# A modulation vector computed with multiply-adds and small matmuls in place of fused dot products

## The chip, the core and the metric

The kernel runs on one core of a Trainium2 chip. The metric is the device time of one execution of the whole program in microseconds. Before the change three executions took 1603.62, 1607.83 and 1608.82 us, a median of 1607.83 us. The profile is of the execution that took 1608.82 us.

The engines are named as in the profile: PE is TensorE (matrix multiplications; PEld is its loading of the stationary operand, the "weights" of the array), DVE is VectorE, ACT is ScalarE, POOL is GpSimd, and SP issues most of the DMA transfers. Each engine works through its own queue in order and waits on semaphores that others raise.

## The reference

The program is a stack of three transformer blocks on 256 tokens of width 1024 in float32: a first block with a feed-forward network, a token mixer and a second feed-forward network, and then a second part with neighbourhood attention, a third feed-forward network, latent attention and a mixture of experts. The second part is modulated by a condition vector `c` of 1024 numbers, and only this computation is changed:

```python
def second_block(x, c, w_ada, b_ada, ...):
    c_act = jax.nn.silu(c)                       # (1, 1024)
    for i in range(DEPTH_2):                     # 2 layers
        mod = c_act @ w_ada[i] + b_ada[i]        # w_ada[i] is (1024, 6144)
        sh_a, sc_a, g_a, sh_f, sc_f, g_f = jnp.split(mod, 6, axis=-1)
        h = _modulate(x, sh_a, sc_a)             # rmsnorm(x) * (1 + scale) + shift
        ...
```

So for each of two layers one vector of 1024 is multiplied by a matrix of 1024 x 6144, 48 MB of weights in all. The feed-forward networks have the form

```python
def swiglu_ffn(x, w_in, w_out):                  # w_in (1024, 5632), w_out (2816, 1024)
    gate, up = jnp.split(x @ w_in, 2, axis=-1)
    return (jax.nn.silu(gate) * up) @ w_out
```

## The kernel before

**A feed-forward stage.** `ffn` runs three times (ffn1, ffn2, ffn3; line numbers are of the kernel before). The hidden width of 2816 is cut into 11 units of 256. A unit j has three weight chunks of 1 MB: gate, up and down. A float32 product is made of three faster ones (`product`, lines 302 to 304): each weight chunk `raw` is split by ScalarE into a rounded high part `whi` (`high`, line 265) and by VectorE into the rest `wlo` (`low`, line 269), and high x high, high x low and low x high are summed in PSUM, TensorE's accumulators. The activations are split in the same way. There are three chunk buffers, A, B and C, taken in turn.

**The order on the engines.** Each engine has an order written out by hand. TensorE's unit is `pe_unit`: the gate product of unit j (48 matmuls that stream 256 columns), the down product of unit j-1 (24 that stream 512 columns), the up product of unit j (48 of 256 columns). VectorE's unit is `dve_unit`: the SwiGLU product of unit j-1 (`v_mult`, line 671) and the low half of its result (`v_hlo`, line 663), then the splits of the up chunk and of the next gate chunk, then the first part of the modulation, the split of the down chunk, and the rest of the modulation. ScalarE has the high half of the product (line 651), three splits and the silu of the gate (line 658). The first and the last unit are written out apart in `pe_ffn` and `dve_ffn`. The SwiGLU product of a unit stands on VectorE behind the modulation of that unit, and the down product of TensorE waits for its low half.

**The modulation.** The 12288 outputs of the two layers are cut into 32 pieces of 384, spread over the units of the three stages: 11, 11 and 10. One transfer of 1.5 MB (`sp_ada`, line 645) brings a piece to `ada_raw`. The weights lie transposed: each of the 128 partitions holds three outputs' rows of 1024 weights. The condition vector is broadcast to all partitions by a 512 KB transfer (line 1086), ScalarE applies silu to it (line 1091), and VectorE forms each output with one fused instruction that multiplies 1024 weights by `cact` and adds them up (`v_ada`, line 686), three per piece, each followed by a short read of the accumulator. The sum lands in a column of `modsum`. `s_ada` then frees `ada_raw` for the next transfer. `take_mod` adds the bias once a layer's pieces are there.

**The small matmuls read below.** In the expert stage at the end of the kernel `p_keys` has, once for each of 8 experts, two 128x128 transposes (line 2374) and two plain float32 matmuls with 128x128 weights and one moving column (line 2376), between split products that stream 512 columns.

## Time and profile before

| | |
|---|---|
| median of 3 executions | 1607.83 us (1603.62 to 1608.82) |
| profiled execution | 1608.82 us, of which the span of the profile is 1606.9 us |
| mean granted clock of TensorE | 0.986 |
| busy, share of the span | TensorE 97%, its weight loads 83%, VectorE 73%, ScalarE 54%, GpSimd 7% |
| chain that ended last | TensorE 90%, VectorE 5%, ScalarE 3% |
| feed-forward stages, about | 14 to 203 us, 410 to 599 us, 762 to 950 us |
| DMA | 386.80 MB, 241 GB/s on average |

A row of a timeline has the start and the duration of an instruction or of some alike, its engine and line, what it writes and reads, and in brackets how long its engine had been idle and what released it. The recorded duration of a matmul is from its entry to its end, and matmuls overlap, so what one costs TensorE is the distance between two starts. Weight loads (PEld) run beside matmuls. A plain float32 matmul is recorded as two passes.

### The profile page before, as it was taken

To read this page: it belongs to the slowest core of one execution; us is meant where nothing else is said; L and a number is where in the kernel's file an instruction comes from. 1 tells how busy PE (TensorE), PEld (TensorE's weight loads), DVE (VectorE), ACT (ScalarE), POOL (GpSimd) and SP (SyncE) were. 2 spreads that over 40 slices of the span, in tenths; PEclk is the share of its full clock that TensorE was granted. 3 is DMA by queue.
4 is the path that set the end of the run, shared out by engine and by line. 5 is a ranking of instruction groups with operands and counts; after the bars stand their busy time and mean duration, and the time that the engine had idled before them with its cause. 6 is when DMAs were issued, how large, how long until landed. Compare 5 with 4: busy or idle time off the path is not lost.

```text
span 1606.9 us, 24289 instructions
## 1 busy us (share of the span) xinstructions
PE 1553.6 (97%) x10100; PEld 1339.7 (83%) x10100; DVE 1167.8 (73%) x1364; ACT 866.2 (54%) x1009; POOL 116.6 (7%) x138
## 2 busy tenths in 40 slices
PE   7999999989999999998999999999999999999998
PEld 7999989877999989856999986578888888888886
DVE  5767769755667676455776653668888988997997
ACT  6343466442543354344434442457777677777775
POOL 0100013210000000061000001700000000000000
PEclk9999999989999999999999999999999999999999
DMA  8877733212688764504777750039998998998993
GB/s 343 316 291 273 255 114 132 73 56 82 278 331 300 298 235 163 178 1 174 300 269 295 271 188 1 1 106 371 340 368 311 368 359 306 370 337 322 370 342 140
DMA packets 52063, 386.80 MB, mean 241 GB/s; under 512 B 5904, under 2 KB 6240, under 8 KB 8048
## 3 DMA queue, kind: packets, MB, share of 16 engines
q1 hardware_dynamic: 50544, 376.68, 63.1%
q0 software_dynamic: 1408, 8.54, 1.4%
q8 instruction: 82, 1.34, 0.3%
q14 instruction: 29, 0.24, 0.0%
HBM read 384.15 MB, written 1.05 MB: 240 GB/s over the span
## 4 chain that ended last, share of the span: by engine, by line
PE 90%; DVE 5%; ACT 3%; issue 1%; DMA 1%; POOL 1%; DVEq 0%; ACTq 0%
PE bank L302 25%; PE bank L304 24%; PE bank L303 24%; PE bank L1285 4%; PE bank L1860 2%; PE bank L1819 1%; PE bank L1850 1%; PE bank L2022 1%; PE bank L1982 1%; PE bank L2329 1%; PE bank L543 1%; PE bank L2363 1%; DVE sb_wlo L269 1%; ACT sb_whi L265 1%; PE bank L2032 0%
## 5 line engine op out<-in xcount | busy, mean ns | idle before, releaser
L269 DVE TENSOR_TENSOR sb_wlo<-sb_raw,sb_whi 128x2048 fp32r<-128x2048 f32 x137 | 313.8, 2292 | 181.6 <-ACT sb_whi L265 181.4
L302 PE MATMUL bank<-sb_xhi,sb_whi 128*128 128x256 f32 x1344 | 382.7, 285 | 4.0 <-DVE sb_xlo L585 2.0
L303 PE MATMUL bank<-sb_xlo,sb_whi 128*128 128x256 f32 x1344 | 380.6, 283 | 0.0
L304 PE MATMUL bank<-sb_xhi,sb_wlo 128*128 128x256 f32 x1344 | 380.5, 283 | 0.0
L265 ACT ACTIVATE sb_whi<-sb_raw 128x2048 fp32r<-128x2048 f32 x137 | 261.4, 1909 | 160.2 <-PE bank L304 156.4
L302 PEld LDWEIGHTS bank<-sb_xhi,sb_whi 128*128 128x128 f32 x1344 | 258.1, 192 | 8.4 <-issue 4.6
L303 PEld LDWEIGHTS bank<-sb_xlo,sb_whi 128*128 128x128 f32 x1344 | 258.3, 192 | 1.2
L304 PEld LDWEIGHTS bank<-sb_xhi,sb_wlo 128*128 128x128 f32 x1344 | 258.2, 192 | 0.0
L2293 DVE TENSOR_TENSOR sb_wlo<-sb_raw,sb_whi 128x2048 fp32r<-128x2048 f32 x84 | 190.8, 2284 | 12.6 <-ACT sb_whi L2287 12.0
L302 PE MATMUL bank<-sb_whi,sb_slots_hi 128*128 128x512 f32 x448 | 181.3, 405 | 0.0
L304 PE MATMUL bank<-sb_whi,sb_slots_lo 128*128 128x512 f32 x448 | 175.9, 393 | 0.0
L303 PE MATMUL bank<-sb_wlo,sb_slots_hi 128*128 128x512 f32 x448 | 175.4, 391 | 0.0
L2287 ACT ACTIVATE sb_whi<-sb_raw 128x2048 fp32r<-128x2048 f32 x84 | 161.0, 1918 | 25.2 <-PE bank L304 24.8
L302 PE MATMUL bank<-sb_whi,sb_hhi 128*128 128x512 f32 x368 | 144.3, 392 | 0.2 <-DVE sb_hlo L663 0.2
L303 PE MATMUL bank<-sb_wlo,sb_hhi 128*128 128x512 f32 x368 | 143.7, 391 | 0.0
L304 PE MATMUL bank<-sb_whi,sb_hlo 128*128 128x512 f32 x368 | 143.7, 390 | 0.0
L686 DVE CUSTOM_DVE_ANT_0 sb_ada_raw<-sb_ada_raw,sb_cact 128x1024 f32<-128x1024 f32 x96 | 114.4, 1219 | 9.4 <-DMA sb_ada_raw<-in_ada 9.4
L304 PEld LDWEIGHTS bank<-sb_whi,sb_slots_lo 128*128 128x128 f32 x448 | 84.1, 188 | 19.3
L303 PEld LDWEIGHTS bank<-sb_wlo,sb_slots_hi 128*128 128x128 f32 x448 | 84.4, 188 | 15.9
L302 PEld LDWEIGHTS bank<-sb_whi,sb_slots_hi 128*128 128x128 f32 x448 | 84.2, 188 | 15.6
L304 PEld LDWEIGHTS bank<-sb_whi,sb_hlo 128*128 128x128 f32 x368 | 69.1, 188 | 15.3
L302 PEld LDWEIGHTS bank<-sb_whi,sb_hhi 128*128 128x128 f32 x368 | 69.1, 188 | 14.8 <-issue 0.4
(460 smaller groups left out, 2439.2 us busy)
## 6 DMA issues: line engine op xcount, KB each, us to landing
sb_raw<-in_ffn SPq DMA_DIRECT2D x98, 1024.0 KB, 5.4
sb_raw<-in_moe SPq DMA_DIRECT2D x86, 1024.0 KB, 6.5
sb_ada_raw<-in_ada SPq DMA_DIRECT2D x32, 1536.0 KB, 8.6
sb_cst<-in_moe SPq DMA_DIRECT2D x28, 1024.0 KB, 6.6
sb_xn<-in_moe SPq DMA_DIRECT2D x27, 1024.0 KB, 6.8
sb_ada_raw<-in_moe SPq DMA_DIRECT2D x27, 1024.0 KB, 7.0
sb_raw<-in_w_in SPq DMA_DIRECT2D x13, 1024.0 KB, 4.8
sb_raw<-in_na_qk SPq DMA_DIRECT2D x8, 1024.0 KB, 4.9
```

The costliest lines, as they stand in the source:

```text
L265: e.activation(whi[s][:, :], raw[s][:, :], ACT.Copy).then_inc(s_hi[s], 1)
L269: e.tensor_tensor(wlo[s][:, :], raw[s][:, :], whi[s][:, :], ALU.subtract).then_inc(s_lo[s], 1)
L302: e.matmul(dst, wh, xh, start=first, stop=False, skip_group_check=skip)
L303: e.matmul(dst, wh, xl, start=False, stop=False, skip_group_check=skip)
L304: return e.matmul(dst, wl, xh, start=False, stop=last, skip_group_check=skip)
L543: l = e.matmul(tile(k)[:, b * P:(b + 1) * P], x[:, b, k * P:(k + 1) * P] if src is None else src[:, b * D + k * P:b * D + (k + 1) * P], di ...
L686: l = e.tensor_tensor_reduce(ada_raw[:, i, :], ada_raw[:, i, :], cact[:, :], 1.0, 0.0, ALU.mult, ALU.add, modsum[:, at:at + 1])
L1285: return pe.step(lambda e: e.matmul(o, l, r, start=start, stop=stop), *after)
L1819: m = pe.step(lambda e, q=q: e.matmul(bk[:, q * T:(q + 1) * T], *scores(i, q), start=mask is None, stop=True), *m_ready(i), m_sread.get(i ...
L1860: m = pe.step(lambda e, kb=kb: e.matmul(bk[hp:hp + HD, 0:T], values(i, kb), pt[i % 2][:, kb, :], start=kb == 0, stop=kb == NB - 1), m_trea ...
L2287: e.activation(highs[c % 4][:, :], ring[(c - 2) % NR], ACT.Copy).then_inc(m_hi, 1)
L2293: e.tensor_tensor(lows[c % 4][:, :], ring[(c - 2) % NR], highs[c % 4][:, :], ALU.subtract).then_inc(m_lo, 1)
```

## The change

The same vector is computed the other way round. The weights are no longer transposed: a piece of 384 outputs has the 1024 inputs on partitions, 8 rows of 384 per partition, in the same 12 KB. The condition vector comes as 8 columns with the small vectors (`c_2` in `VECTORS`), its own broadcast transfer goes, and silu works on 128x8. VectorE forms a partial sum `ada_acc` of 128x384: one multiply by a per-partition scalar and seven multiply-adds that each read the accumulator before them, ordered by a new semaphore `s_chain`; four instructions stand where the first two sums were, four where the third was. What is left is a sum over the 128 partitions, and TensorE makes it (`p_ada`): three float32 matmuls with a 128x128 part of `ada_acc` as weights and one column of ones moving, into three columns of PSUM bank 7, which nothing else uses meanwhile. `p_ada` of unit j-1 stands after the gate product of unit j and ahead of the down product of unit j-1. It waits for the eighth VectorE instruction (`s_ada`), and VectorE waits for it (`s_adr`) before it writes `ada_acc` again. The transfer of the next piece still waits for `s_ada` only. `take_mod` reads bank 7 in place of `modsum`.

```diff
@@ ffn @@
-            def v_ada(e, j, tiles):
+            def v_ada(e, j, ks):

                 g = ada_first + j
-                if 0 in tiles:
+                if 0 in ks:
                     e.wait_ge(s_ada_raw, 16 * g + 16)
-                    if g == 0:
-                        e.wait_ge(s_cact, 1)
-                for i in tiles:
-                    at = g * ADA_T + i
-                    l = e.tensor_tensor_reduce(ada_raw[:, i, :], ada_raw[:, i, :], cact[:, :], 1.0, 0.0, ALU.mult, ALU.add,
-                                               modsum[:, at:at + 1])
-                    if i == ADA_T - 1:
-                        l.then_inc(s_ada, 1)
+                    if g:
+                        e.wait_ge(s_adr, g)
+                for k in ks:
+                    if k == 0:
+                        l = e.tensor_scalar(ada_acc[:, :], ada_raw[:, 0, :], cact[:, 0:1], None, ALU.mult)
+                    else:
+                        e.wait_ge(s_chain, g * (KT - 1) + k)
+                        l = e.scalar_tensor_tensor(ada_acc[:, :], ada_raw[:, k, :], cact[:, k:k + 1], ada_acc[:, :],
+                                                   ALU.mult, ALU.add)
+                    l.then_inc(s_ada if k == KT - 1 else s_chain, 1)
+
+            def p_ada(e, j):
+
+                g = ada_first + j
+                e.wait_ge(s_ada, g + 1)
+                for i in range(ADA_W // P):
+                    at = g * (ADA_W // P) + i
+                    l = e.matmul(MODP[:, at:at + 1], ada_acc[:, i * P:(i + 1) * P], ones[:, 0:1], start=True, stop=True)
+                l.then_inc(s_adr, 1)
...
@@ dve_unit @@
                 if has_ada(j):
-                    v_ada(e, j, (0, 1))
+                    v_ada(e, j, range(4))
                 low(e, C_, b0[C_] + j)
                 if has_ada(j):
-                    v_ada(e, j, (2,))
+                    v_ada(e, j, range(4, KT))

             def pe_unit(e, j):
                 p_in(e, j, A_, GATE, s_silu)
+                if has_ada(j - 1):
+                    p_ada(e, j - 1)
                 p_down(e, j - 1, C_, b0[C_] + j - 1)
                 p_in(e, j, B_, UP, s_mult)
...
@@ pe_ffn @@
                 p_in(e, n - 1, A_, GATE, s_silu)
+                if has_ada(n - 2):
+                    p_ada(e, n - 2)
                 p_in(e, n - 1, B_, UP, s_mult)
                 p_down(e, n - 2, C_, b0[C_] + n - 2)
+                if has_ada(n - 1):
+                    p_ada(e, n - 1)
                 p_down(e, n - 1, A_, b0[A_] + n, True)
...
@@ opening @@
-            e.dma_start(cact[:, :], bass.AP(tensor=row.tensor, offset=row.offset, ap=[[0, P], [1, D]])).then_inc(got_c, 16)
...
-            e.activation(cact[:, :], cact[:, :], ACT.Silu).then_inc(s_cact, 1)
...
+        m_cact = act.step(lambda e: e.activation(cact[:, :], vec[:, VEC["c_2"]:VEC["c_2"] + KT], ACT.Silu))
+        dve.wait(m_cact)
...
@@ layout @@
-    ada = g["w_ada_2"].transpose(0, 2, 1).reshape(ADA_UNITS, ADA_T, P, D).transpose(0, 2, 1, 3)
+    ada = g["w_ada_2"].reshape(2, KT, P, 6 * D // ADA_W, ADA_W).transpose(0, 3, 2, 1, 4)
```

On TensorE the first such place is in ffn1, where the gate product of unit 1 (`sb_xhi`, `sb_xlo` as moving or stationary activations) meets the down product of unit 0 (`sb_hhi`). Before:

```order
L302 MATMUL bank<-sb_xhi,sb_whi 128x256
L303 MATMUL bank<-sb_xlo,sb_whi 128x256
L304 MATMUL bank<-sb_xhi,sb_wlo 128x256
L302 MATMUL bank<-sb_whi,sb_hhi 128x512
L303 MATMUL bank<-sb_wlo,sb_hhi 128x512
L304 MATMUL bank<-sb_whi,sb_hlo 128x512
```

and now:

```order
L302 MATMUL bank<-sb_xhi,sb_whi 128x256
L303 MATMUL bank<-sb_xlo,sb_whi 128x256
L304 MATMUL bank<-sb_xhi,sb_wlo 128x256
L699 MATMUL bank<-sb_cst,sb_ada_acc 128x1 x3
L302 MATMUL bank<-sb_whi,sb_hhi 128x512
L303 MATMUL bank<-sb_wlo,sb_hhi 128x512
L304 MATMUL bank<-sb_whi,sb_hlo 128x512
```

Three matmuls have come in, and this group stands 32 times in the program; all else on TensorE keeps its order.

On VectorE, unit 1 of ffn1 from the low half of unit 0 to the low half of unit 1 (`sb_ada_raw` holds the piece, `sb_raw` a chunk). Before:

```order
L663 TENSOR_TENSOR sb_hlo<-sb_h,sb_hhi 128x512
L269 TENSOR_TENSOR sb_wlo<-sb_raw,sb_whi 128x2048 x2
L686 ISA sb_ada_raw,sb_modsum<-sb_ada_raw,sb_cact 128x1024
L686 ISA sb_modsum 128x1
L686 ISA sb_ada_raw,sb_modsum<-sb_ada_raw,sb_cact 128x1024
L686 ISA sb_modsum 128x1
L269 TENSOR_TENSOR sb_wlo<-sb_raw,sb_whi 128x2048
L686 ISA sb_ada_raw,sb_modsum<-sb_ada_raw,sb_cact 128x1024
L686 ISA sb_modsum 128x1
L671 TENSOR_TENSOR sb_h<-sb_sil,bank 128x512
L663 TENSOR_TENSOR sb_hlo_odd<-sb_h,sb_hhi_odd 128x512
```

and now:

```order
L663 TENSOR_TENSOR sb_hlo<-sb_h,sb_hhi 128x512
L269 TENSOR_TENSOR sb_wlo<-sb_raw,sb_whi 128x2048 x2
L686 TENSOR_SCALAR sb_ada_acc<-sb_ada_raw,sb_cact 128x384
L689 SCALAR_TENSOR_TENSOR sb_ada_acc<-sb_ada_raw,sb_cact,sb_ada_acc 128x384 x3
L269 TENSOR_TENSOR sb_wlo<-sb_raw,sb_whi 128x2048
L689 SCALAR_TENSOR_TENSOR sb_ada_acc<-sb_ada_raw,sb_cact,sb_ada_acc 128x384 x4
L671 TENSOR_TENSOR sb_h<-sb_sil,bank 128x512
L663 TENSOR_TENSOR sb_hlo_odd<-sb_h,sb_hhi_odd 128x512
```

Four short instructions stand in the place of two sums, and four in the place of one, ahead of the SwiGLU product (L671).

On ScalarE at the opening, the splits (L265) around the table load and the silu of the condition; the difference of the two programs:

```order
-L265 ACTIVATE sb_whi<-sb_raw 128x2048 x2
-L1091 ACT_TABLE_LOAD
-L1091 ACTIVATE sb_cact<-sb_cact 128x1024
+L265 ACTIVATE sb_whi<-sb_raw 128x2048
+L1096 ACT_TABLE_LOAD
+L1096 ACTIVATE sb_cact<-sb_vec 128x8
+L265 ACTIVATE sb_whi<-sb_raw 128x2048
 L658 ACTIVATE sb_sil<-bank 128x512
```

The table load and the now small silu have moved ahead of the second of the two splits.

## Rows read from the trace of the kernel before

**Rows 1.** the page, busy time of each engine, share of the span, instructions

```profile
PE 1553.6 (97%) x10100; PEld 1339.7 (83%) x10100; DVE 1167.8 (73%) x1364; ACT 866.2 (54%) x1009; POOL 116.6 (7%) x138
```

**Rows 2.** by stretch: us, PE, PEld, DVE, ACT, POOL busy, clock, DMA share, GB/s

```profile
core 0: us, PE busy (x) PEld busy (x) DVE busy (x) ACT busy (x) POOL busy (x), PEclk, DMA share, GB/s
60.00:185.00 125.00, 125.00 (x890) 118.00 (x890) 85.50 (x82) 49.71 (x37) 0.00 (x0) 1.00 0.76 278
```

**Rows 3.** timeline of VectorE: start us, us, instruction, [idle before <-releaser]

```profile
60.86 0.69 DVE L671 TENSOR_TENSOR sb_h<-sb_sil,bank 128x512 f32<-128x512 f32 x1 [0.30 <-PE bank L304]
62.25 0.69 DVE L663 TENSOR_TENSOR sb_hlo<-sb_h,sb_hhi 128x512 fp32r<-128x512 f32 x1 [0.70 <-ACT sb_hhi L651]
...
76.30 1.22 DVE L686 CUSTOM_DVE_ANT_0 sb_ada_raw<-sb_ada_raw,sb_cact 128x1024 f32<-128x1024 f32 x1
...
77.84 0.69 DVE L671 TENSOR_TENSOR sb_h<-sb_sil,bank 128x512 f32<-128x512 f32 x1 [0.31 <-PE bank L304]
```

**Rows 4.** timeline of ScalarE, silu of the same unit

```profile
66.62 0.60 ACT L658 ACTIVATE sb_sil<-bank 128x512 f32<-128x512 f32 x1 [2.60 <-PE bank L304]
```

**Rows 5.** timeline of TensorE, small float32 matmuls in the expert stage

```profile
1139.34 0.40 PE L304 MATMUL bank<-sb_whi,sb_slots_lo 128*128 128x512 f32 x1
1139.58 0.38 PE L2374 MATMUL bank<-sb_cst,sb_pick 128*128 128x128 f32 x2
1139.80 0.50 PE L2376 MATMUL bank<-sb_pr,sb_pick 128*128 128x1 f32 x4
1140.16 0.48 PE L302 MATMUL bank<-sb_whi,sb_slots_hi 128*128 128x512 f32 x1
1140.48 0.39 PE L303 MATMUL bank<-sb_wlo,sb_slots_hi 128*128 128x512 f32 x1
1140.71 0.40 PE L304 MATMUL bank<-sb_whi,sb_slots_lo 128*128 128x512 f32 x1
```

**Rows 6.** timeline of TensorE's weight loads, the same place

```profile
1139.69 0.53 PEld L2376 LDWEIGHTS bank<-sb_pr,sb_pick 128*128 128x128 f32 x4
```

**Rows 7.** VectorE by line and shape: count | busy us, mean ns | idle

```profile
L580 DVE SCALAR_TENSOR_TENSOR sb_xlo<-bank,sb_vec,sb_xhi 128x256 fp32r<-128x256 f32 x16 | 6.6, 476 | 1.1 <-ACT sb_xhi L572 1.1
...
L396 DVE TENSOR_SCALAR sb_sil<-sb_cst,sb_root 128x128 f32<-128x128 f32 x12 | 3.4, 287 | 0.4
L401 DVE SCALAR_TENSOR_TENSOR sb_x<-sb_x,sb_root,sb_ada_raw 128x512 f32<-128x512 f32 x4 | 2.8, 748 | 0.1
...
L521 DVE TENSOR_SCALAR sb_x<-sb_ada_raw,sb_first_root 128x512 f32<-128x512 f32 x4 | 1.7, 477 | 0.0
```

**Rows 8.** timeline of VectorE, a cast and what depends on it

```profile
761.39 0.29 DVE L583 CAST sb_xhi<-sb_xn 128x256 fp32r<-128x256 f32 x1
761.71 0.42 DVE L585 TENSOR_TENSOR sb_xlo<-sb_xn,sb_xhi 128x256 fp32r<-128x256 f32 x1
```

**Rows 9.** timeline of VectorE, start of the third feed-forward stage

```profile
774.53 1.23 DVE L686 CUSTOM_DVE_ANT_0 sb_ada_raw<-sb_ada_raw,sb_cact 128x1024 f32<-128x1024 f32 x1 [0.62 <-DMA sb_ada_raw<-in_ada]
...
777.97 0.68 DVE L671 TENSOR_TENSOR sb_h<-sb_sil,bank 128x512 f32<-128x512 f32 x1
```

**Rows 10.** timeline of TensorE, the same place

```profile
780.20 0.47 PE L302 MATMUL bank<-sb_whi,sb_hhi 128*128 128x512 f32 x1 [0.21 <-DVE sb_hlo L663]
```

**Rows 11.** timeline of ScalarE, opening of the kernel

```profile
19.48 1.28 ACT L1091 ACT_TABLE_LOAD   x1
20.77 1.06 ACT L1091 ACTIVATE sb_cact<-sb_cact 128x1024 f32<-128x1024 f32 x1
```

**Rows 12.** timelines of TensorE and VectorE, opening of the kernel

```profile
26.50 0.39 PE L302 MATMUL bank<-sb_xhi,sb_whi 128*128 128x256 f32 x1 [0.46 <-DVE sb_wlo L269]
...
32.35 0.40 PE L302 MATMUL bank<-sb_whi,sb_hhi 128*128 128x512 f32 x1
...
31.18 0.69 DVE L663 TENSOR_TENSOR sb_hlo<-sb_h,sb_hhi 128x512 fp32r<-128x512 f32 x1 [0.70 <-ACT sb_hhi L651]
```

**Rows 13.** waits: in total, times, longest us

```profile
DVE sb_ada_raw L686 <- DMA sb_ada_raw<-in_ada: 9.4, 9, 3.2
```

**Rows 14.** transfers of modulation weights, 32 of 1536 KB

```profile
DMA to landing us min/median/max: 6.6/8.6/11.3
```

More of the change, by code:

```diff
@@ L43 @@
 MIX_ORDER = (9, 10, 2, 1, 11, 3, 5, 6, 7, 8, 12, 4, 0)
-ADA_T = 3
-ADA_UNITS = 2 * 6 * D // (ADA_T * P)
+ADA_W = 384
+ADA_UNITS = 2 * 6 * D // ADA_W
 MODS = 6 * KT
@@ L189, in build_program @@
         sil = sb("sil", [P, 2, T])
-        ada_raw = sb("ada_raw", [P, ADA_T, D])
-        cact = sb("cact", [P, D])
-        modsum = sb("modsum", [P, 2 * MODS])
+        ada_raw = sb("ada_raw", [P, KT, ADA_W])
+        ada_acc = sb("ada_acc", [P, ADA_W])
+        cact = sb("cact", [P, KT])
         mod = sb("mod", [P, 2, MODS])
@@ L792, in sp_ffn @@
             def sp_ffn(e):
-                if ada_row is not None:
-                    ada_row(e)
                 if not rolled:
@@ L839, in dve_ffn @@
                 if has_ada(0):
-                    v_ada(e, 0, range(ADA_T))
+                    v_ada(e, 0, range(KT))
                 units(e, dve_unit)
@@ L846, in dve_ffn @@
                 if has_ada(n - 1):
-                    v_ada(e, n - 1, (0, 1))
+                    v_ada(e, n - 1, range(4))
                 low(e, A_, b0[A_] + n)
@@ L851, in dve_ffn @@
                 if has_ada(n - 1):
-                    v_ada(e, n - 1, (2,))
+                    v_ada(e, n - 1, range(4, KT))
                 if following:
@@ L1111, in take_mod @@
             b = VEC["b_ada_2"] + layer * MODS
-            mt = dve.step(lambda e: e.tensor_tensor(mod[:, layer, :], modsum[:, layer * MODS:(layer + 1) * MODS],
-                                                    vec[:, b:b + MODS], ALU.add), (s_ada, pieces))
+            mt = dve.step(lambda e: e.tensor_tensor(mod[:, layer, :], MODP[:, layer * MODS:(layer + 1) * MODS],
+                                                    vec[:, b:b + MODS], ALU.add), (s_adr, pieces))
             for i in (1, 4):
@@ L2651, in layout @@
     qkv = g["na_w_qkv_2"][0]
-    ada = g["w_ada_2"].transpose(0, 2, 1).reshape(ADA_UNITS, ADA_T, P, D).transpose(0, 2, 1, 3)
+    ada = g["w_ada_2"].reshape(2, KT, P, 6 * D // ADA_W, ADA_W).transpose(0, 3, 2, 1, 4)
     moe_in, moe_out = g["moe_w_gu_2"][0], g["moe_w_down_2"][0]
     return {
-        "x": tiles(g["x"][0]), "vec": vec, "rows": np.stack([g["norm_final"], g["final_norm_2"], g["c_2"][0]]), "cst": main, "att": att,
+        "x": tiles(g["x"][0]), "vec": vec, "rows": np.stack([g["norm_final"], g["final_norm_2"]]), "cst": main, "att": att,
         "ffn1": ffn_chunks(g["ffn1_w_in"][0], g["ffn1_w_out"][0]),
```

18 lines of the change are left out of this document (6 added, 12 removed).

## The prediction, made before the changed kernel was run

> **What bounds the kernel now.** I read the page's first part, the busy time by stretch, the TensorE and VectorE timelines of one unit, and then the places where TensorE stands still. The page has TensorE busy 97% of the span and VectorE 73% [rows 1]. All modulation work lies inside the three feed-forward stages, so those stages are what matters. From 60 to 185 us, the steady part of the first, TensorE is busy for 125.00 of 125.00 us at a granted clock of 1.00, which is the 2.4 GHz level [rows 2]. Nothing there is waiting time: anything put on TensorE's queue lengthens the stage by its own issue time, and VectorE, busy 85.5 of 125 us, does not set the pace.
>
> One unit is 16.98 us, from one SwiGLU product on VectorE (60.86) to the next (77.84), each released by TensorE after VectorE had idled 0.3 us [rows 3]. Inside it TensorE does the gate product (ends 66.62, where ScalarE's silu is released [rows 4]), the down product of the unit before, and the up product.
>
> **VectorE's side of the change.** Removed are 96 weighted sums over 128x1024. At the start of the third stage three run from 774.53 to 777.97, so a unit's three take 3.44 us, 1.15 each [rows 9]. Added are one multiply (tensor_scalar) and seven multiply-adds (scalar_tensor_tensor) on 128x384 per unit, each waiting for the one before. No row has this shape. A multiply-add of 128x256 took 476 ns and one of 128x512 took 748 ns; halfway is 0.61 us for 384 columns. The multiply took 287 ns at 128 columns and 477 ns at 512, so 0.41 us [rows 7]. A dependent instruction starts about 0.03 us after its predecessor's end: 761.39 + 0.29 = 761.68 against 761.71 [rows 8]. So 0.45 + 7 x 0.64 = 4.9 us a unit, 1.45 us more than before; the bounds are 8 x 0.48 = 3.8 and 8 x 0.78 = 6.2 us.
>
> In steady units this is hidden. The first four replace two sums (2.4 us for 2.3), so the third weight split is as good as unmoved. The last four (2.5 us) replace one sum of 1.15 us, which started at 76.30, so the next SwiGLU product moves from 77.84 to about 78.9. Its low half was finished at 62.25 + 0.69 = 62.94 in the unit shown, and TensorE wanted it at 66.62 [rows 3, 4]: 3.7 us of cover, of which 1.1 is used. ScalarE's split of the up weights stands behind it and is 1.1 us later too, but its product starts only when the whole down product is done. The cover is gone only when the last four take 1.15 + 0.4 + 3.7 = 5.2 us, 1.3 us each; then each further 0.1 us per instruction would cost 0.4 us a unit, 13 us in all.
>
> The Trainium skill (VectorE: DVE Perf Modes, The DRAIN you can't avoid) says each Vector operation is followed by a pipeline flush of about its duration less 266 ns. By that rule a multiply-add of 0.61 us would cost 0.95 us, the last four 3.8 us and all eight 7.2 us: the cover would still hold, and the sum would grow by 2.3 us at each of the two starts below. The rows do not agree that it stands behind the recorded duration, since the next instruction starts 0.03 us after the end [rows 8].
>
> **Where it is not hidden.** At the start of the third stage the chain runs through the weighted sums: data landed at 774.5, sums until 777.97, SwiGLU product, low half, and TensorE, having run dry, starts the down product at 780.20 [rows 9, 10]. All of the extra 1.45 us counts here, and the first group of new matmuls is hidden in that wait.
>
> At the opening, the table load (19.48, 1.28 us) and the silu of 128x1024 (20.77, 1.06 us) stood in front of the split that TensorE waited for at 26.50 (0.46 us idle) [rows 11, 12]. The table load stays, one split earlier; the silu shrinks to 128x8, about 0.2 us, and its 512 KB broadcast load goes. Two weight splits still follow one another on VectorE, so the gain is the idle 0.46 us at most; I take 0.5. But the first down product, at 32.35, follows a low half that ended at 31.18 + 0.69 = 31.87 [rows 12]. With sums 1.45 us longer and started 0.5 us earlier it ends at 32.9 and TensorE starts at 33.2 instead of 32.35: this place costs 0.85 us altogether, its matmul group included.
>
> **TensorE's side: the term that decides.** After every unit's gate product come three plain float32 matmuls with 128x128 weights and one moving column, 32 groups. The trace has the same form: after a 128x512 stream, two 128x128 transposes and two matmuls with a 128x1 result, recorded as 2 and 4 passes. The streaming matmuls before and after are 0.23 us apart, so three steps without them would be 0.69 us; from 1139.34 to 1140.71 it took 1.37, so the insertion cost 0.68. The transposes hold 0.22 of it (1139.58 to 1139.80), which leaves 0.46 for four passes: 0.36 until the next stream starts, 0.09 each, and 0.09 to 0.10 before that stream's second matmul [rows 5]. This pattern stands 8 times with times within 0.01 us. For six passes it is 6 x 0.09 + 0.1 = 0.64, or 1.5 x 0.46 = 0.69; I take 0.66. The weight loads say the same: four last 0.53 us [rows 6], so six at most 0.80. Bounds: 6 x 0.09 = 0.54 and 0.80; outside them nothing, if the loads slipped under the preceding matmuls, and 6 x 0.40 = 2.4 us if each pass took as long as the record of a 128x512 matmul beside it and overlapped nothing.
>
> The wait of a group for VectorE is free: the sums stand before the SwiGLU product on VectorE, and the down product behind the group needs that product's low half anyway. The last unit of a stage has its sums after the low half: 2.5 us behind about 2.1 us of product and halves, inside the down product of 5.5 us before it. VectorE's new wait for TensorE (the accumulator being free) is for a group a third of a unit back. The DMA for the next sums is issued 1.4 us later; landing takes 6.6 to 11.3 us, and VectorE already waited for it 9 times, at most 3.2 us [rows 13, 14]. Landing, both halves and the split between them are 8.6 + 2.4 + 2.2 + 2.5 = 15.7 us in a unit that will be 17.6. At the slow landing in the second stage I add 0.3 us once.
>
> **Sum.** 30 groups x 0.66 = 19.8; first stage's opening 0.85; third stage's start 1.45; second stage's 0.3: 22.4 us. The profiled execution took 1608.82 us (span 1606.9), so 1631.2; it stood 1.0 us above the median of the three runs shown, so I forecast 1630.2 us, 1.4% slower. With the bounds 0.54 and 0.80 per group: 1626.6 and 1634.4.
>
> **Rivals.**
> The seam costs more. The proxy runs between 128x512 streams, and the real groups between a 128x256 and a 128x512 one. If changing from the split format to float32 and back cost a further 0.3 us, it would be 9 us: 1639. Against: the proxy makes the same change both ways.
>
> The modulation loads come late. Were every landing at the slowest, 11.3 us, the loop load, sums, next load would be 11.3 + 7.1 = 18.4 us against 17.6, and 30 units at 0.8 us, less some 4 us of cover, give 1630 + 20 = 1650. For: the nine waits. Against: the median of 8.6, and a bias load that will run further ahead of the later issue.
>
> No pass overlaps: 30 x (2.4 - 0.66) = 52 us more, 1682; the start-to-start times of 0.09 us speak against it [rows 5].
>
> TensorE hides the groups. If weights for a pass were fetched under the 128x256 matmuls ahead and one column cost next to nothing, only 1.45 - 0.5 would remain: 1609, no change. The Trainium skill (TensorE: Matmul & The Clock Gate, Step-by-step: what each phase is for) describes a reorder window that pulls weight loads ahead of matmuls in flight, and its section on the issue gap has about 25 ns as the floor for small ones; by that six passes would be 0.15 us, the sum 7 us. Only the first of the six has a stream ahead of it to hide under, and the four recorded passes were 0.09 apart [rows 5], so I give it little.
>
> Faster. One mechanism could do it: the opening. With 512 KB less to load and 0.86 us less on ScalarE, the first units start earlier. It decides only if a group costs under 0.02 us, and TensorE's idle time there bounds it at 0.7 us: 1607.1. To be a measurable gain it would need loads that start everything 5 us earlier, for which no row speaks.
>
> **Chances.** Forecast as summed 0.78 (own range 1625 to 1637), dearer seam 0.10, late loads 0.05, no overlap 0.02, hidden groups 0.04, faster 0.01. About 0.3% (5 us) is what a measurement of this kernel can tell from no change. Slower than that: 0.94, leaving 0.01 of the forecast case to the band; within it 0.05; faster 0.01. The range 1620 to 1642 takes in the dearer seam and leaves out the far cases.
>
> **What would show it.** The feed-forward units at 17.6 us instead of 16.98, TensorE still fully busy in them; groups of six passes, 0.09 us apart; sums of 8 instructions in 4.9 us, the SwiGLU product 1.1 us later against TensorE; TensorE's wait at the third stage 1.45 us longer. A unit still at 17.0 us would make the main term wrong; idle time of TensorE ahead of the down product would mean that VectorE or the loads took over.

## The result and the profile of the changed kernel

The kernel after took 1632.74 us in the median of four runs (1627.26 to 1639.19); the kernel before took 1608.32 us beside it (1603.62 to 1609.01). The ratio is 1.0162, with a 95% interval of 1.0142 to 1.0181: the change makes the kernel slower, by 24 us from median to median and by 1.6%, 26 us, by the ratio. The forecast was 1630.2 us, its own range 1625 to 1637 us.

The spans of the two profiled executions are 1606.9 and 1626.9 us, 20.0 apart. The first line below is the busy time of each engine on the page of the kernel after; it answers to [rows 1]. The second is its steady stretch of the first feed-forward stage, by the columns of [rows 2].

```profile
PE 1572.8 (97%) x10292; PEld 1359.5 (84%) x10292; DVE 1203.0 (74%) x1428; ACT 864.5 (53%) x1009; POOL 116.5 (7%) x138
```

```profile
60.00:185.00 125.00, 125.00 (x894) 118.00 (x893) 90.22 (x94) 47.25 (x35) 0.00 (x0) 1.00 0.73 266
```

TensorE has 192 instructions more (32 groups of six passes) and is still busy for 125.00 of 125.00 us at a granted clock of 1.00. VectorE is busy 4.7 us longer in this stretch and still idle for 35 of 125 us. TensorE bounds the stage as before, with more to issue.

One unit, on VectorE and then on TensorE (timelines: start, duration, engine and line, operation, idle before and its releaser), answers to [rows 3]:

```profile
59.75 2.58 DVE L689 SCALAR_TENSOR_TENSOR sb_ada_acc<-sb_ada_raw,sb_cact,sb_ada_acc 128x384 f32<-128x384 f32 x4
62.24 0.68 DVE L671 TENSOR_TENSOR sb_h<-sb_sil,bank 128x512 f32<-128x512 f32 x1
...
71.69 0.41 DVE L686 TENSOR_SCALAR sb_ada_acc<-sb_ada_raw,sb_cact 128x384 f32<-128x384 f32 x1
72.14 1.93 DVE L689 SCALAR_TENSOR_TENSOR sb_ada_acc<-sb_ada_raw,sb_cact,sb_ada_acc 128x384 f32<-128x384 f32 x3
...
77.39 2.58 DVE L689 SCALAR_TENSOR_TENSOR sb_ada_acc<-sb_ada_raw,sb_cact,sb_ada_acc 128x384 f32<-128x384 f32 x4
79.88 0.68 DVE L671 TENSOR_TENSOR sb_h<-sb_sil,bank 128x512 f32<-128x512 f32 x1
```

```profile
66.73 0.28 PE L304 MATMUL bank<-sb_xhi,sb_wlo 128*128 128x256 f32 x1
66.86 0.73 PE L699 MATMUL bank<-sb_cst,sb_ada_acc 128*128 128x1 f32 x6
67.44 0.48 PE L302 MATMUL bank<-sb_whi,sb_hhi 128*128 128x512 f32 x1
```

The unit from 62.24 to 79.88 is 17.64 us long where it was 16.98; its neighbours are 17.79 where they were 17.09. So a unit is 0.66 or 0.70 us longer, 0.68 on average. The group of small matmuls starts without a wait at 66.86 and the down product at 67.44.

Where the 20.0 us stand. Each stage is taken to end where VectorE starts the first of the additions that close it; the last row ends at the start of the last output operations, and some 4.2 us behind them are in neither column:

| stretch | before, us | after, us | difference |
|---|---|---|---|
| start to the end of the first feed-forward stage | 198.60 | 205.38 | +6.78 |
| token mixer | 203.88 | 200.51 | -3.37 |
| second feed-forward stage | 192.84 | 200.53 | +7.69 |
| neighbourhood attention | 156.03 | 155.83 | -0.20 |
| third feed-forward stage | 195.24 | 202.36 | +7.12 |
| latent attention, expert stage, end | 656.12 | 658.02 | +1.90 |

The three stages with modulation work lose 21.6 us. The other three rows run unchanged code. Of the mixer, this is the stretch in the kernel before and in the kernel after:

```profile
198.60:402.48 203.88, 187.76 (x2145) 169.76 (x2144) 139.66 (x245) 100.16 (x142) 33.57 (x31) 0.93 0.28 94
```

```profile
205.38:405.89 200.51, 183.75 (x2145) 166.50 (x2144) 139.56 (x244) 99.21 (x141) 33.60 (x31) 0.96 0.28 96
```

TensorE did the same 2145 instructions in 4.0 us less, at a granted clock of 0.96 instead of 0.93. Over the thirteen traces of this study the mixer took between 199.14 and 204.45 us. Both of the slower changed kernels below run the same mixer in 203.28 us (the group twice) and 204.45 us (four multiply-adds more), so the 3.4 us are scatter, of the clock for the most part, and not an effect of the change. The stages have to be compared one by one; the difference of the spans alone would have put the price at 20.0 us, and the medians put it at 24.4. The traced execution of the kernel after was also a fast one: its span is 1626.9 us, where 22 of the 23 executions of this kernel on record have 1627.9 to 1637.4.

### The profile page after: what moved, and what is told of

It is laid out like the page before. It is cut to its first block, busy times and chain, and to the rows that moved or that the text cites. A ratio compares the mean times of both kernels' runs of the same rounds, so it can differ in the third digit from the quotient of the medians.

```text
span 1626.9 us, 24767 instructions
## 1 busy us (share of the span) xinstructions
PE 1572.8 (97%) x10292; PEld 1359.5 (84%) x10292; DVE 1203.0 (74%) x1428; ACT 864.5 (53%) x1009; POOL 116.5 (7%) x138
## 4 chain that ended last, share of the span: by engine, by line
PE 87%; DVE 7%; ACT 4%; issue 1%; DMA 1%; POOL 1%; DVEq 0%; ACTq 0%
PE bank L302 24%; PE bank L304 23%; PE bank L303 23%; PE bank L1289 4%; DVE sb_wlo L269 2%; PE bank L1864 2%; PE bank L1823 1%; ACT sb_whi L265 1%; PE bank L1854 1%; PE bank L699 1%; PE bank L2026 1%; PE bank L1986 1%; DVE sb_ada_acc L689 1%; PE bank L2333 1%; PE bank L2367 1%
## 5 line engine op out<-in xcount | busy, mean ns | idle before, releaser
L265 ACT ACTIVATE sb_whi<-sb_raw 128x2048 fp32r<-128x2048 f32 x137 | 261.4, 1908 | 175.2 <-PE bank L304 171.7
L689 DVE SCALAR_TENSOR_TENSOR sb_ada_acc<-sb_ada_raw,sb_cact,sb_ada_acc 128x384 f32<-128x384 f32 x224 | 138.6, 619 | 6.9
```

The source lines that it names most:

```text
L265: e.activation(whi[s][:, :], raw[s][:, :], ACT.Copy).then_inc(s_hi[s], 1)
L689: l = e.scalar_tensor_tensor(ada_acc[:, :], ada_raw[:, k, :], cact[:, k:k + 1], ada_acc[:, :], ALU.mult, ALU.add)
```

## The experiments

Each is told against the kernel before that ran beside it.

**The kernel before, once more.** 

> The kernel before, unchanged, profiled once more. It asks how far two profiles of one program differ in the stages that the change does not touch. Theory (the token mixer's and the expert stage's differences of -3.4 and +1.9 us between the two traces are scatter of the granted clock, not an effect): the mixer, from the first add at the end of the first feed-forward stage to the first add behind the mixer, 203.9 us in one trace of it, comes out anywhere from 200 to 206 us, the feed-forward stages within 0.3 us of 169.6 us from first SwiGLU product to first add, and the time within 0.2% of the kernel before. Rival (the mixer became faster by the change): the mixer at 203.9 us within 0.5 us again.

It took 1608.13 us (10 runs), ratio 1.0005 (0.9995 to 1.0015). A difference under about 0.15% cannot be told. The token mixer took 203.25 us in this trace, inside the range of the theory but only 0.6 us from the rival's figure, so this trace alone does not decide between the two; the mixers of the kernels below do.

**The matmuls alone**, in the kernel before, on constants:

```diff
+            def p_group(e):
+                for i in range(3):
+                    e.matmul(bank[7][:, i:i + 1], ident, ones[:, 0:1], start=True, stop=True)
...
+                if has_ada(j - 1):
+                    p_group(e)
```

> The kernel before with its fused dot products, and three float32 matmuls with 128x128 constant weights and one moving column added on TensorE at the 32 places of the change, into PSUM columns that nobody reads; they wait for nothing. Theory (TensorE's issue time is the cost): 31 groups at 0.66 us add 20.5 us, 1.3%, and a unit is 17.64 us. Rival (the longer chain on VectorE and the later loads carry a good part of the 24 us): 12 us or less. Rival (TensorE's small matmuls are dear only because they wait for fresh sums): under 5 us.

It took 1629.34 us (1624.42 to 1631.71), ratio 1.0126 (1.0102 to 1.0151). Its units are 17.63 and 17.76 us, and this is its timeline of TensorE in one of them:

```profile
67.39 0.28 PE L304 MATMUL bank<-sb_xhi,sb_wlo 128*128 128x256 f32 x1
67.50 0.73 PE L694 MATMUL bank<-sb_cst 128*128 128x1 f32 x6
68.09 0.48 PE L302 MATMUL bank<-sb_whi,sb_hhi 128*128 128x512 f32 x1
```

The group depends on nothing, and 0.59 us pass from its start to the down product, as in the kernel after (0.58). The price is issue time of TensorE, not a wait for the sums, and with 21.7 us (20.2 in the three stages of the traces) it makes up nearly all of the loss. Both rivals fall.

**The sums alone**, without the matmuls; this kernel leaves out the sum over the partitions, and its modulation is the bias alone:

```diff
-                for i in range(ADA_W // P):
-                    at = g * (ADA_W // P) + i
-                    l = e.matmul(MODP[:, at:at + 1], ada_acc[:, i * P:(i + 1) * P], ones[:, 0:1], start=True, stop=True)
-                l.then_inc(s_adr, 1)
+                e.sem_inc(s_adr, 1)
```

> The changed kernel without its 96 small matmuls: TensorE waits for the partial sum and signals at once, and the modulation is the bias alone (the product with the weights is left out of the result). Theory: the third stage's start costs 1.45 us, the ends of the stages 0.3 us each, the opening gives 0.5 back: 1 to 3 us over the kernel before, a unit at 16.98 us. Rival (VectorE's chain is a part of the steady cost): 8 us or more, a unit above 17.1 us.

It took 1616.16 us (1614.36 to 1618.13), ratio 1.0056 (1.0037 to 1.0074): 8.5 us slower, where 1 to 3 were expected. That is the rival's total but not its mechanism: the steady units are unchanged (16.96 and 17.12 us), and the loss is at the starts and ends of the stages. The waits of TensorE behind VectorE there are 0.96 us at the opening, 0.43 and 2.49 at the other two starts and 0.77 in each last unit, 6.2 us in all where the kernel before has 0.7. The timeline of TensorE in this kernel, at the start of the third stage and in its last unit:

```profile
783.78 0.54 PE L302 MATMUL bank<-sb_whi,sb_hhi 128*128 128x512 f32 x1 [2.49 <-DVE sb_hlo L663]
784.11 0.63 PE L303 MATMUL bank<-sb_wlo,sb_hhi 128*128 128x512 f32 x1
784.54 0.63 PE L304 MATMUL bank<-sb_whi,sb_hlo 128*128 128x512 f32 x1
...
787.10 0.56 PE L304 MATMUL bank<-sb_whi,sb_hlo 128*128 128x512 f32 x1
787.50 0.39 PE L302 MATMUL bank<-sb_whi,sb_hhi 128*128 128x512 f32 x1
787.73 0.40 PE L303 MATMUL bank<-sb_wlo,sb_hhi 128*128 128x512 f32 x1
...
939.70 0.39 PE L302 MATMUL bank<-sb_xhi,sb_whi 128*128 128x256 f32 x1 [0.77 <-DVE sb_wlo L269]
```

Three things are to be seen. TensorE waited 2.49 us for the low half, where it waited 0.21 before [rows 10]. After the wait the steps are 0.43 us apart (784.11 to 784.54) until 787.10 and then 0.23 again: for eight steps the clock was at its 1.2 GHz level instead of 2.4, and that costs another 8 x 0.2 = 1.6 us. And in the last unit of each stage the up product now waits for the low split of its weights (0.77, 0.76 and 0.77 us), since the low split stands behind the last four multiply-adds on VectorE. Part of the 2.49 us is a late load, which VectorE's timeline of the same kernel shows:

```profile
776.66 0.42 DVE L686 TENSOR_SCALAR sb_ada_acc<-sb_ada_raw,sb_cact 128x384 f32<-128x384 f32 x1 [1.44 <-DMA sb_ada_raw<-in_ada]
```

In the kernel after no load was late there. The length of the units is not the reason: in every trace this load is issued 5.6 us behind the stage's first product, and what differs is when it lands. In the trace of the next kernel, the group twice, whose units are longer still, it came latest:

```profile
804.73 0.42 DVE L686 TENSOR_SCALAR sb_ada_acc<-sb_ada_raw,sb_cact 128x384 f32<-128x384 f32 x1 [1.65 <-DMA sb_ada_raw<-in_ada]
```

The two parts of the change do not add. By the medians they cost 8.5 and 21.7 us alone and 24.4 together, by the three stages of the traces 9.0, 20.2 and 21.6. Some 3 of these 7.6 us are the late load and the low clock behind it, which the trace of the kernel after happened not to have. The rest is cover: the first group of a stage lies in a wait that is there anyway, and in the last unit the group gives VectorE time.

**The group twice**, 12 passes in place of 6:

```diff
-                for i in range(ADA_W // P):
+                for i in 2 * tuple(range(ADA_W // P)):
```

> The changed kernel with each group's three matmuls made twice into the same columns, 12 passes in place of 6. Theory (each pass costs its own weight load, 0.09 us from start to start, and about 0.1 us once a group): 31 x 0.55 to 0.66 = 17 to 20 us more than the changed kernel, 41 to 45 us over the kernel before, a unit at 18.2 to 18.3 us. Rival (most of a group is the switch from the split format to float32 and back, paid once): under 8 us more, a unit at 17.9 us or less.

It took 1652.84 us (1652.03 to 1654.16), ratio 1.028 (1.0262 to 1.0297), 20 us over the kernel after. Its units are 18.34 and 18.46 us, 0.70 and 0.67 more, and a little over the 18.2 to 18.3 expected. One group in its timelines of TensorE and of the weight loads:

```profile
86.77 1.40 PE L699 MATMUL bank<-sb_cst,sb_ada_acc 128*128 128x1 f32 x12
88.03 0.48 PE L302 MATMUL bank<-sb_whi,sb_hhi_odd 128*128 128x512 f32 x1
...
86.65 1.43 PEld L699 LDWEIGHTS bank<-sb_cst,sb_ada_acc 128*128 128x128 f32 x12
```

Until the next stream 1.26 us pass, 0.68 more than for six passes. The second group costs as much as the first, so a fixed price of a seam does not show: a pass costs 0.68 / 6 = 0.113 us. The weight loads say the same: twelve in 1.43 us.

**The first unit's sums behind the low half** of its product, and the group behind the first down product:

```diff
-                if has_ada(0):
-                    v_ada(e, 0, range(KT))
...
+                if isinstance(j, int) and j == 1 and has_ada(0):
+                    v_ada(e, 0, range(KT))
```

> The changed kernel with the whole partial sum of unit 0 of each feed-forward stage placed behind the SwiGLU product and its low half on VectorE, and its matmul group behind the first down product on TensorE; nothing else moves. Theory (at the stages' starts the longer sums hold up the first down product; in the changed kernel TensorE is idle 0.3 to 0.5 us by the rows there, with the group inside the wait): the wait goes, the group stays on the path, so 1 to 3 us less than the changed kernel, and the third stage's first down product starts 17.2 us after the stage's first matmul in place of 18.8. Rival (the starts cost nothing beyond the groups): within 0.5 us of the changed kernel, with the same rows idle.

It took 1630.68 us (1625.37 to 1633.12), ratio 1.0146 (1.0129 to 1.0163). The median is 2 us below that of the kernel after, but the two intervals overlap, and the trace does not place the gain: the three stages took 205.83, 200.54 and 203.15 us against 205.38, 200.53 and 202.36. The wait has moved to the second unit:

```profile
50.12 0.47 PE L302 MATMUL bank<-sb_whi,sb_hhi_odd 128*128 128x512 f32 x1 [0.60 <-DVE sb_hlo_odd L663]
...
808.76 0.47 PE L302 MATMUL bank<-sb_whi,sb_hhi_odd 128*128 128x512 f32 x1 [1.17 <-DVE sb_hlo_odd L663]
```

The expectation on the first wait was right (the third stage's first down product starts 17.55 us behind its first product, expected 17.2, in place of 18.79), and the gain it named is not shown.

**Four and eight multiply-adds more** per group, by zero:

```diff
+                    for i in range(4):
+                        l.then_inc(s_chain, 1)
+                        e.wait_ge(s_chain, g * (KT - 1 + 4) + KT + i)
+                        l = e.scalar_tensor_tensor(ada_acc[:, :], ada_raw[:, k, :], 0.0, ada_acc[:, :],
+                                                   ALU.mult, ALU.add)
```

> The changed kernel with four more multiply-adds (by zero, so the sum is unchanged) at the end of each unit's partial sum, 2.6 us more of dependent work on VectorE ahead of the SwiGLU product. Theory (in a steady unit the low half of the product is ready 3.1 us before TensorE wants it, 64.31 against 67.44): steady units stay at 17.64 and 17.79 us, but each stage's first and last unit lose about 2.5 us, 13 to 18 us over the changed kernel. Rival (VectorE or the loads are already at their limit in the steady units): units of 18 us or more and over 25 us in all.

> The same with eight more multiply-adds, 5.2 us more per unit: beyond the cover. Theory: the low half comes 2.0 us too late in every steady unit, which becomes 19.6 to 19.8 us; with 24 to 27 such units and about 5 us at each of six starts and ends, 70 to 90 us over the changed kernel. Rival (the cover is wider than the rows say): units below 18 us.

With four it took 1659.69 us (two runs), ratio 1.0321 (1.03 to 1.0342): 27 us over the kernel after, where 13 to 18 were expected. The steady units are 17.64 and 17.78 us, unchanged as expected: the cover that the prediction worked out is there. So the rival has the total (over 25 us) and not the reason: it is the starts and ends of the stages that cost more than expected. In its timeline of TensorE these waits stand in the first stage:

```profile
32.91 0.83 PE L707 MATMUL bank<-sb_cst,sb_ada_acc 128*128 128x1 f32 x6 [1.11 <-DVE sb_ada_acc L697]
...
34.99 0.47 PE L302 MATMUL bank<-sb_whi,sb_hhi 128*128 128x512 f32 x1 [1.25 <-DVE sb_hlo L663]
...
198.65 0.39 PE L302 MATMUL bank<-sb_xhi,sb_whi 128*128 128x256 f32 x1 [2.57 <-DVE sb_wlo L269]
...
213.19 0.83 PE L707 MATMUL bank<-sb_cst,sb_ada_acc 128*128 128x1 f32 x6 [1.43 <-DVE sb_ada_acc L697]
```

The stretches that begin at two of them, and one in the steady part (us, then busy time of PE, PEld, DVE, ACT and POOL, granted clock, DMA share, GB/s):

```profile
34.99:39.00 4.01, 4.01 (x11) 3.16 (x12) 3.05 (x2) 3.21 (x3) 0.00 (x0) 0.57 0.99 412
198.65:203.00 4.35, 4.35 (x24) 4.35 (x24) 3.41 (x5) 1.42 (x1) 0.00 (x0) 0.61 0.79 272
...
150.00:185.00 35.00, 35.00 (x251) 32.97 (x250) 29.52 (x35) 12.87 (x11) 0.00 (x0) 1.00 0.73 266
```

All the waits for sums, halves and splits in the three stages add up to 18.9 us, where the kernel after has 1.5. Behind five of them (34.99, 198.65, 612.71, 818.06 and 982.79) the clock stood at 0.51 to 0.65 for 3.0 to 5.8 us, which loses an estimated 9.5 us more at (1 - clock) x time. The 17.4 and 9.5 us make 26.9, about the 27 between the medians; the three stages of the two traces differ by 28.6.

With eight it took 1751.78 us (two runs), ratio 1.0894 (1.0872 to 1.0915): 119 us over the kernel after, where 70 to 90 were expected. The units are 19.4 to 21.1 us, expected 19.6 to 19.8. Now the cover is gone in every unit. The timeline of TensorE in one unit, and the same wait in the unit before; then two stretches of the first, and one of the unit before:

```profile
79.84 0.47 PE L302 MATMUL bank<-sb_whi,sb_hhi 128*128 128x512 f32 x1 [1.25 <-DVE sb_hlo L663]
...
99.25 0.47 PE L302 MATMUL bank<-sb_whi,sb_hhi_odd 128*128 128x512 f32 x1 [1.25 <-DVE sb_hlo_odd L663]
...
100.24 0.63 PE L302 MATMUL bank<-sb_whi,sb_hhi_odd 128*128 128x512 f32 x1
100.67 0.63 PE L303 MATMUL bank<-sb_wlo,sb_hhi_odd 128*128 128x512 f32 x1
...
103.21 0.39 PE L303 MATMUL bank<-sb_wlo,sb_hhi_odd 128*128 128x512 f32 x1
103.44 0.39 PE L304 MATMUL bank<-sb_whi,sb_hlo_odd 128*128 128x512 f32 x1
```

```profile
99.25:103.21 3.96, 3.96 (x11) 3.13 (x11) 3.00 (x2) 3.21 (x3) 0.00 (x0) 0.57 0.78 323
103.21:117.00 13.79, 13.79 (x103) 13.14 (x102) 11.77 (x16) 1.92 (x1) 0.00 (x0) 1.00 0.68 230
...
79.84:83.80 3.96, 3.96 (x18) 3.29 (x19) 3.00 (x2) 3.22 (x3) 0.00 (x0) 1.00 0.81 329
```

At 99.25 a wait of 1.25 us is followed by 3.96 us at a clock of 0.57, which loses 3.96 x 0.43 = 1.7 us: more than the wait itself. At 79.84 the same wait is followed by a clock of 1.00. Of the 24 such waits inside the stages 15 have the low clock behind them and 9 have not; the units are about 21.0 us in the first case and 19.4 to 19.7 in the second, near what was expected. The expectation priced the wait alone, and that leaves out 15 x 1.7 = 25 us.

**The small matmuls in the rounded format**, with two columns, a single pass each. The two runs differ in where the wait for the constants of one stands:

```diff
-                    l = e.matmul(MODP[:, at:at + 1], ada_acc[:, i * P:(i + 1) * P], ones[:, 0:1], start=True, stop=True)
+                    l = e.matmul(MODP[:, 2 * at:2 * at + 2], ada_rnd[:, i * P:(i + 1) * P], one_rnd[:, :], start=True, stop=True)
...
+        m_one = act.step(lambda e: e.activation(one_rnd[:, :], ones[:, 0:2], ACT.Copy))
+        pe.wait(m_one)      # first run; in the second: dve.wait(m_one)
```

> The changed kernel with the last multiply-add writing the partial sum in the rounded 32-bit format of the split products, and the three matmuls in that format with two moving columns of ones, so that each is one pass in place of two; the partial sums lose low bits by it. Theory (a group costs its number of weight loads, 0.11 us each): a group of 3 passes is 0.34 us, a unit 17.3 us, 10 us less than the changed kernel, about 14 us over the kernel before. Rival (a fixed cost of the group, or a cost of the matmul instruction whatever its passes): a unit above 17.5 us and under 4 us saved.

The first took 1631.89 us (1626.01 to 1632.66), ratio 1.015 (1.0133 to 1.0167), hardly less than the kernel after. Its units are 17.32 and 17.47 us, so the saving was there, and one wait of the experiment's own making gave most of it back; this row is the first product of TensorE:

```profile
18.82 0.58 PE L304 MATMUL bank<-sb_xhi,sb_whi 128*128 128x256 f32 x1 [6.38 <-ACT sb_one_rnd L1101]
```

> The kernel after with its three small matmuls in the rounded fp32 format (two columns each, one recorded pass instead of two), as in the run before it; here TensorE's first matmuls no longer wait for the constants of one. That run's units repeated every 17.31 and 17.47 us, so three single passes cost a unit 0.35 us where six cost 0.68. Theory (TensorE issue time, by passes): the 6.38 us that TensorE waited at the opening are gone, units stay at 17.31 and 17.47 us, and the time is 30 x 0.33 = 10 us under the kernel after, 1620 to 1625 us, about 12 over the kernel before. Rival (the price is the seam and the wait, not the passes; the gain of the run before was a shorter unit that something later gives back): 1628 to 1633 us.

Mended, it took 1624.58 us (1620.78 to 1625.96), ratio 1.0099 (1.0084 to 1.0114), 8 us below the kernel after, as the theory said; the three stages of its trace are 7.1 us shorter. A unit of its timeline of TensorE:

```profile
66.85 0.28 PE L306 MATMUL bank<-sb_xhi,sb_wlo 128*128 128x256 f32 x1
66.97 0.39 PE L702 MATMUL bank<-sb_one_rnd,sb_ada_rnd 128*128 128x2 f32 x3
67.23 0.48 PE L304 MATMUL bank<-sb_whi,sb_hhi 128*128 128x512 f32 x1
```

Three passes cost a unit 0.36 us (17.39 against 17.035 on average), six cost 0.68 and twelve 1.365: 0.12, 0.113 and 0.114 us a pass. The price goes by passes, to within some 0.03 us a unit. The 0.32 us a unit would be 9.6 us; 8 arrived, since shorter groups hide less of the sums: the first down product now waits 1.04 us at the opening and 1.18 in the third stage, and the last units 0.53, 0.81 and 0.53, some 3 us of waits more than in the kernel after.

**Both mends together.** 

> Both mends together: three single passes a unit in the rounded format, and in each stage's first unit the sums issued behind the low half of the product, with the group behind the first down product. Theory: the two gains add, since one is issue time in every unit and the other a wait at each stage's start: 10 + 2 us under the kernel after, 1618 to 1623 us, with no wait of the first down product for its low half and the waits of the next unit's low half (0.6 and 1.17 us in the run with that order alone) still there; still 9 to 13 us over the kernel before. Rival (the waits overlap with the passes saved): no more than the run with the rounded format alone.

It took 1623.06 us (1621.11 to 1625.54), ratio 1.0101 (1.0087 to 1.0116). That cannot be told from the rounded format alone, so the rival held: moving the sums gives nothing here. TensorE waits 1.27 and 0.55 us for the odd low half instead.

**The kernel before with its first unit's sums behind the low half.** 

> The kernel before, with one edit: in the first unit of each gated stage its seven multiply-adds are issued behind the low half of the product instead of ahead of it. Theory: TensorE's short wait for the low half at each stage's start (0.46 us at the opening and in the third stage) goes, and little else moves, since VectorE is not what bounds the units: 0 to 1.5 us faster, 1607 to 1608.5 us, not above 1.000 in its ratio by more than 0.001. Rival (the sums that come later delay the next unit's low half, as they did in the kernel after with that order, by 0.6 and 1.17 us): the same or up to 2 us slower, with new waits for the odd low half.

It took 1607.66 us (12 runs, 1603.70 to 1611.85), ratio 1.0002 (0.9992 to 1.0013). In its trace the stages took 197.75, 192.84 and 194.62 us against 198.60, 192.84 and 195.24: 1.5 us, which is below what the runs can tell. Of it 0.84 us is an earlier start of the first product, as between two traces of one program; what the edit itself moved is the third stage's first down product, 17.54 us behind the stage's first product in place of 17.92. At the opening the theory had the wrong wait: the 0.46 us there is for the low split of a weight chunk [rows 12], and it is still 0.44 us. No version tried here beats the kernel before.

## Why the prediction came out

**Right: what decides.** TensorE had no idle time in the steady units [rows 2], so issue time added there lengthens each unit. The matmuls alone, the doubled group and the halved group each moved the unit by their passes and nothing else. The trace gives 0.68 us a group against the 0.66 taken from [rows 5]. Ten groups count in the first stage, eleven in the second and nine in the third, 30 as predicted: 20.4 us against 19.8.

**Wrong: how the group's price is made up.** The prediction had 0.09 us a pass and 0.1 fixed. The doubled group would then have cost 0.54 us more a unit, and it cost 0.68. The price is 0.113 to 0.12 us a pass with hardly anything fixed. The total came out because the row it was scaled from, four passes, is near the six wanted, and that is luck as far as the split goes; by the wrong split, three passes would have come out at 0.37 us (measured 0.36) and twelve at 1.18 (measured 1.37). The better row was the one of the weight loads [rows 6]: four in 0.53 us, where the groups show six in 0.76. Their records overlap, so the price of one is in the differences: (0.76 - 0.53) / 2 = 0.115 us, and (1.43 - 0.76) / 6 = 0.112 with the doubled group. The prediction divided 0.53 by four and read it as an upper bound of 0.80 only.

```profile
66.74 0.76 PEld L699 LDWEIGHTS bank<-sb_cst,sb_ada_acc 128*128 128x128 f32 x6
```

**Right: the sums.** Predicted 4.9 us for eight in a row, from two other shapes; at the start of the third stage the kernel after has (VectorE)

```profile
784.71 0.42 DVE L686 TENSOR_SCALAR sb_ada_acc<-sb_ada_raw,sb_cact 128x384 f32<-128x384 f32 x1
785.17 4.55 DVE L689 SCALAR_TENSOR_TENSOR sb_ada_acc<-sb_ada_raw,sb_cact,sb_ada_acc 128x384 f32<-128x384 f32 x7
789.63 0.68 DVE L671 TENSOR_TENSOR sb_h<-sb_sil,bank 128x512 f32<-128x512 f32 x1
```

which is 4.92 us from 784.71 to 789.63. The flush behind each operation that the Trainium skill names (VectorE: DVE Perf Modes, The DRAIN you can't avoid) would have made it 7.2 by the prediction's estimate; in these rows nothing stands behind the recorded durations. The cover in the steady units was real: eleven multiply-adds a unit instead of seven still left them at 17.64 and 17.78 us. With fifteen the cover is gone.

**Wrong in size: the opening**, +0.85 us predicted: TensorE's first down product at 33.2 us. It came at 32.02, where before it was 32.35 [rows 12].

```profile
15.51 0.36 PE L302 MATMUL bank<-sb_xhi,sb_whi 128*128 128x256 f32 x1 [0.18 <-DVE sb_xlo L580]
...
32.02 0.47 PE L302 MATMUL bank<-sb_whi,sb_hhi 128*128 128x512 f32 x1 [0.34 <-DVE sb_hlo L663]
```

Two things are mixed in that. The row at 15.51 us is the second half of TensorE's first product; in the kernel before it started at 16.20, 0.69 later. But in two kernels that change nothing ahead of it against these two, it started at 15.36 (the kernel before with the moved sums) and 16.72 (the sums alone). So this start moves by more than 1 us from trace to trace, and the 0.69 us is scatter. From there to the first down product it took 16.15 us before and 16.51 after: 0.36 us longer, which is the change's own share, and less than half of the 0.85. The step that was off is the gain ahead of the sums, put at the idle 0.46 us of TensorE at most. TensorE's first product began at 12.91 us before and at 12.22 after; the first sum started 13.46 us behind that before and 12.67 after, 0.79 us earlier, since ScalarE's silu took 0.21 us in place of 1.06. Against sums 1.49 us longer that leaves 0.70, and a third of a microsecond of it went into slack that the low half had before.

**The start of the third stage**, +1.45 us: right in what the sums add, too high for this trace. Measured from the first product of the stage it was 0.87: 762.28 to 780.20 before, 773.05 to 791.84 after. The sums are 1.48 us longer (4.92 against 3.44), but their load came earlier: the first sum started 12.25 us behind the stage's first product before and 11.66 after. That is scatter of one landing: the load is issued 5.6 us behind that product in every trace, and the first sum started 13.07 us behind it in the sums alone and 13.28 in the group twice. With the load as late as in the kernel before, 0.87 + 0.59 = 1.46 us would be the estimate, so the 0.87 flatters the change.

**Missed: the last unit of each stage.** The prediction weighed the sums there against the down product and left out the low split queued behind them on VectorE. The up product waits for it:

```profile
191.68 0.39 PE L302 MATMUL bank<-sb_xhi,sb_whi 128*128 128x256 f32 x1 [0.20 <-DVE sb_wlo L269]
...
951.53 0.39 PE L302 MATMUL bank<-sb_xhi,sb_whi 128*128 128x256 f32 x1 [0.20 <-DVE sb_wlo L269]
```

The second stage has 0.19 at 592.64; together 0.6 us. It stayed small because the group of matmuls behind the gate product gives VectorE 0.7 us more; in the run without matmuls it was 0.77 each time.

**The loads.** The 0.3 us put down for late landings did not come. The landing times in the kernel after are:

```profile
DMA to landing us min/median/max: 6.0/6.4/10.4
```

The median was 8.6 us before [rows 14]. All runs with the new sums had 6.3 to 6.8 us, and all with the old ones 8.4 to 8.6, so it goes with the sums or with the new layout of the weights and not with the matmuls; which, and why, was not tried.

**The sum of the steps** as measured: 20.4 + 0.36 - 0.69 + 0.87 + 0.6 = 21.5 us, against 22.4 predicted and 21.6 read from the three stages. The medians lie 24.4 us apart (the interval of the ratio is 23 to 29 us). Of the 3 us between the trace and the medians no cause is shown, beyond the late load and the low clock that other executions may have had; the granted clock in the unchanged stages moves a span by as much from one execution to the next.

**The rivals.** A dearer seam falls with the doubled group. Groups hidden under the stream, an estimated 0.15 us for six passes by the Trainium skill's floor of about 25 ns for small matmuls (TensorE: Matmul & The Clock Gate, Back-to-back issue gap), fall too: each pass brings its own load of 128x128 weights, and these follow one another 0.11 to 0.12 us apart. Late loads held up TensorE nowhere in the kernel after; they did at the start of the third stage in the sums alone (776.66) and in the group twice (804.73).

## What to carry to other kernels

Where an engine shows no idle time in a stretch, work moved onto it costs its full issue time per repetition, however small its arithmetic: count the passes and take the spacing of the weight loads, not the columns streamed. Relieving or loading an engine with cover changes nothing in the steady part and shows only at the starts and ends of a stage; there, list everything queued behind the instructions that grow, to the last split. A wait of TensorE that grows, here to 1.25 us and more, has to be priced together with the steps at the lower clock that may follow it.

## What the runs showed of the hardware

After waits of 2.49 us (the sums alone at 783.78) and 2.56 to 2.57 us (four more multiply-adds at 198.65, 612.71 and 982.79) the granted clock was 0.51 to 0.65 over the next 3.0 to 4.9 us, in the sums alone with 128x512 steps 0.43 us apart instead of 0.23; each time this lost an estimated 1.5 to 1.7 us. After a single wait of 0.96 to 1.44 us the clock stayed at 1.00 in nine places: in the sums alone at 33.29 us, with the moved sums at 808.76, in the rounded format at 790.87 (first run) and at 32.44 and 789.18 (second), with both mends at 50.41, and with four more multiply-adds at 213.19, 468.36 and 627.03. In six of the nine a group of narrow matmuls stands right ahead of the wait, and that group had not waited itself.

Where the group had waited too, and the down product behind it then waited 1.25 us, both happened. With four more multiply-adds the clock fell at 34.99 and 818.06 and held at 449.45; the waits ahead of the group were 1.11, 1.69 and 0.70 us. With eight more, where the wait ahead of the group was 0.11 to 0.14 us in 23 of 24 cases, it fell in 15 and held in 9. What decides between these cases is open.

A plain float32 matmul of 128x128 weights and one column is recorded as two passes, each 0.113 us, and one in the rounded format with two columns as one pass of 0.12 us. The split products' matmuls of 256 columns, each with its own weights too, start 0.12 us apart (66.73 and 66.86 in the kernel after): at this width a pass of one column is no cheaper than one of 256. That the weight load sets this price fits the loads' spacing; no run here changed the loads without the passes.
